# RWKV inverse: units of ten chunks in place of five, with eight projection products behind each

## The diff under test

One unit now holds all ten chunks of a level and direction, its sums spread over two adjacent PSUM banks (4 and 5, or 6 and 7, in turn), five chunks in each. There are 10 units in a round, and eight projection products stand behind each of them, 80 in a round as before. ScalarE's copy and VectorE's sum take both banks in one instruction. The two places where ScalarE takes a gate tile out of PSUM between copies move from units 2 and 11 to units 1 and 5. The products that couple the two 32x32 halves of a chunk, behind the levels, also go over all ten chunks as one unit, since they use the same `HALVES`.

```diff
-        HALVES = ((0, 5), (5, 5))
+        HALVES = ((0, NCH),)
+        HC = NCH // 2
         UNITS, LEV = len(HALVES), 5
...
+        def level_sums(q):
+            b = 4 + 2 * (q % 2)
+            return ps[:, b:b + 2, 0:HC * 3 * BL].rearrange("p b (c l) -> p b c l", c=HC)
+
+        def by_halves(ap):
+            return ap.rearrange("p (b c) l -> p b c l", b=2)
...
                             for c in range(c0, c0 + n):
-                                o = cols(4 + q % 4, n, 3 * BL)[:, c - c0, :]
+                                o = level_sums(q)[:, c // HC, c % HC, :]
...
                             mm.then_inc(sem("inv_sums"), 1)
-                            fill(4)
+                            fill(8)
...
-                            if q == 2:
+                            if q == 1:
                                 take_gate(r, 2)
-                            if q == 11:
+                            if q == 5:
                                 take_gate(r, 3)
                             W("inv_sums", 2 * UNITS * LEV * r + q + 1)
-                            A(X[d][:, c0:c0 + n, 1, 0:w], cols(4 + q % 4, n, 3 * BL)[:, :, 0:w], ACT.Copy).then_inc(sem("inv_copied"), 1)
+                            A(by_halves(X[d][:, c0:c0 + n, 1, 0:w]), level_sums(q)[:, :, :, 0:w], ACT.Copy).then_inc(sem("inv_copied"), 1)
...
-                            V.tensor_tensor(X[d][:, c0:c0 + n, 2, 0:BL], X[d][:, c0:c0 + n, 2, 0:BL], cols(4 + q % 4, n, 3 * BL)[:, :, L:3 * BL],
-                                            ALU.add).then_inc(sem("inv_added"), 1)
+                            T_ = by_halves(X[d][:, c0:c0 + n, 2, 0:BL])
+                            V.tensor_tensor(T_, T_, level_sums(q)[:, :, :, L:3 * BL], ALU.add).then_inc(sem("inv_added"), 1)
```

## The program it belongs to

```python
def step(s, inp):
    r_t, w_t, k_t, v_t, kk_t, a_t = inp
    sa = jnp.einsum('bhvk,bhk->bhv', s, -kk_t)
    s = (s * w_t[:, :, None, :] + sa[..., None] * (kk_t * a_t)[:, :, None, :]
         + v_t[..., None] * k_t[:, :, None, :])
    return s, jnp.einsum('bhvk,bhk->bhv', s, r_t)
```

## The kernel as it stood

| | |
|---|---|
| median of 3 runs | 4439.65 us (4436.41 to 4440.8) |
| profiled execution, its own time | 4442.36 us |
| span of its trace | 4440.5 us |
| mean granted TensorE clock | 0.964 |
| TensorE matmul busy | 4133.5 us, 93% |
| VectorE, ScalarE, GpSimd busy | 1293.5, 528.5, 239.5 us |
| block products of the inverse (line 614) | 12160 records, from 306.9 to 1690.8 us |
| projection products of the RWKV stage (line 552) | 3584 records, 1034.9 us busy |

### Its profile

One profiled execution on the slowest core, in us unless ns is written; L12 is line 12 of the kernel. 1 busy time (PEld: TensorE's weight loads), 2 busy tenths in 40 slices (PEclk: granted clock), 3 DMA queues, 4 the chain that ended last, 5 costly groups with the idle time before them and its releaser, 6 DMA issues. The chain is left out here.

```text
span 4440.5 us, 101627 instructions
## 1 busy us (share of the span) xinstructions
PE 4133.5 (93%) x47537; PEld 2444.1 (55%) x47537; DVE 1293.5 (29%) x2587; ACT 528.5 (12%) x1048; POOL 239.5 (5%) x522
## 2 busy tenths in 40 slices
PE   5999999999999996999999879999959999999995
PEld 2676777677777775777777545544433333333331
DVE  1133351524425142244444531111140111112112
ACT  1022121212212221011111000000010000000001
POOL 1010101101011011000000000000000000000000
PEclk7999999999999997999999989999979999999997
DMA  9221121212111112221212048862169999999997
GB/s 355 66 60 47 54 59 39 64 38 64 47 51 50 49 57 65 59 60 50 61 51 61 22 165 285 277 227 62 66 236 363 382 387 401 391 391 397 390 389 275
DMA packets 414712, 734.04 MB, mean 165 GB/s; under 512 B 16270, under 2 KB 259284, under 8 KB 391380
## 3 DMA queue, kind: packets, MB, share of 16 engines
q1 hardware_dynamic: 405364, 686.12, 43.3%
q0 software_dynamic: 8928, 41.43, 3.3%
HBM read 686.59 MB, written 40.89 MB: 164 GB/s over the span
## 5 line engine op out<-in xcount | busy, mean ns | idle before, releaser
L552 PE MATMUL psR<-hT,slot 128*128 128x320 f32 x3584 | 1034.9, 441 | 6.2 <-PEq L346 6.2
L552 PEld LDWEIGHTS psR<-hT,slot 128*128 128x128 f32 x3584 | 664.4, 190 | 276.2 <-issue 17.5
L1167 PE MATMUL psH<-hT,slot 128*128 128x320 f32 x1536 | 427.8, 437 | 18.7 <-PEq L55 18.7
L1167 PEld LDWEIGHTS psH<-hT,slot 128*128 128x128 f32 x1536 | 288.7, 191 | 135.3 <-issue 20.3
L1167 PE MATMUL psH<-hT,whg 128*128 128x320 f32 x1024 | 283.4, 433 | 0.0
L1458 PE MATMUL psM<-branches,slot 128*128 128x512 f32 x512 | 265.6, 601 | 8.2 <-PEq L55 8.2
L1167 PEld LDWEIGHTS psH<-hT,whg 128*128 128x128 f32 x1024 | 192.4, 190 | 77.1
L2052 DVE SCALAR_TENSOR_TENSOR slot<-slot,psE 128x512 f32<-128x512 f32 (+1 forms) x32 | 16.3, 550 | 584.6 <-ACT slot L2012 584.6
L614 PEld LDWEIGHTS psR<-X 32*32 32x32 f32 x12160 | 133.1, 108 | 83.5 <-issue 82.6
L967 DVE TENSOR_TENSOR X<-X,psR 128x160 f32<-128x160 f32 x128 | 41.1, 321 | 460.9 <-ACT X L846 388.6
L614 PE MATMUL psR<-X 32*32 32x32 f32 (+1 forms) x12160 | 155.5, 200 | 15.1 <-issue 14.9
(11 more groups left out here) (375 smaller groups left out, 4856.2 us busy)
## 6 DMA issues: line engine op xcount, KB each, us to landing
slot<-in_w_in SPq DMA_DIRECT2D x83, 1024.0 KB, 6.0
hT<-in_ada_w SPq DMA_DIRECT2D x64, 1024.0 KB, 8.2
hT<-in_moe_w_gate SPq DMA_DIRECT2D x48, 1024.0 KB, 19.2
branches<-in_moe_w_up SPq DMA_DIRECT2D x48, 1024.0 KB, 18.9
mergedT<-in_moe_w_gate SPq DMA_DIRECT2D x45, 1024.0 KB, 20.8
mergedT<-in_moe_w_down SPq DMA_DIRECT2D x40, 1024.0 KB, 19.8
hT<-in_moe_w_down SPq DMA_DIRECT2D x40, 1024.0 KB, 20.7
branches<-in_moe_w_down SPq DMA_DIRECT2D x40, 1024.0 KB, 23.2
```

Source lines behind the costliest of these rows:

```text
L552: mm = nc.tensor.matmul(ps[:, 2 * (n % 2) + h, 0:HALF], w[n % SLOTS][:, k, :], S["hT"][:, k, h * HALF:(h + 1) * HALF], start=(k == 0), sto ...
L1167: mm = nc.tensor.matmul(ps[:, b + h, 0:HALF], w[i][:, k, :], S["hT"][:, k, h * HALF:(h + 1) * HALF], start=(k == 0), stop=(k == KT - 1))
```

## Forecast, written ahead of the run

TensorE was taken to bound the RWKV stage; 74 fewer changes between product kinds at 0.34 us save 25 us, less about 0.5 us for waits in the last round, giving 4415 us, between 4404 and 4428.

## Timing with the edit

The kernel needs nearly the same time, 0.30% more.

The changed kernel took 4448.86 us (median of 18 runs, 4442.69 to 4459.64); the kernel before, run beside it, 4436.43 us (4430.11 to 4440.8). The ratio is 1.0030, with a 95% interval from 1.0023 to 1.0037: 0.3% slower, where 4415 us, 0.6% under the 4439.65 us measured until then, was forecast.

A forecast was written before the change was run, and what follows sets the result against it.

The forecast's parts named there:

- The forecast of 25 us gained: RWKV inverse, all rounds: 74 fewer changes between block and projection products at 0.34 us each save 25 us.
- the strongest rival: Inverse: bursts of 160 records outrun TensorE's instruction feeding, adding 43 us, giving 4458 us; slower had chance 0.03.
- TensorE bounds the stage: RWKV stage: in the inverse TensorE goes between small block products and projection products without waiting; it sets the end.
- The wider copy and sum expose no wait: Inverse: ScalarE's copy and VectorE's sum stay hidden behind eight projection products (4.3 us), but for some tenths at the end.
- A change between product kinds: Inverse on TensorE: each unit's fixed cost is about 0.34 us, 0.20 in projection products plus 0.14 per block burst.

## Looking back

### Why the prediction was wrong

**The main cause.** A burst of 160 block records, of the small 32x32 products of ten chunks, can have more instructions than TensorE has at hand, and it then stops in the middle until the next piece arrives. TensorE's program comes in pieces of 16,384 bytes, 256 instructions or 128 pairs of weight load and product. In the RWKV stage of both kernels no two pieces were fetched less than 3.3 us apart, and where bursts ran back to back 3.5 to 3.9 us passed from one stop to the next. Five chunks are 80 pairs, 0.8 to 1.0 us, and eight projection records behind them 2.35 us, so 128 pairs last at least 0.8 + 2.35 + 0.5 = 3.6 us and the supply just holds. Ten chunks are 160 pairs in 1.5 to 1.9 us: of 22 units in which two boundaries of pieces fall into the burst or just behind it, 14 stopped, for 0.6 to 2.4 us, and for up to 4.7 us where the fetch met a load of weights. All 17 stops ended 1.2 to 1.5 us after the end of a fetch of instructions. In seven rounds that made 28.6 us of stops in place of 3.6, and 8.5 us more lost to a lower clock, together more than the 25 us that the change saves. With the order of TensorE's instructions put back and all else of the change kept, the kernel took 1.0002 of the time before; with the new order alone, 1.0030, the whole loss. With 64 instructions put in ahead, ten of eleven stops moved to units that counting had named beforehand.

The Trainium skill, "Runtime: NRT & Kernel Launch", section "Instruction fetch mechanics", says that an engine's instructions are refilled in 16 KiB blocks of 256; the traces agree, with 373 packets of 16,384 bytes and all stops at one place modulo 256. The same section calls the cost of crossing such a boundary mostly hidden. For bursts of small products these runs say otherwise: 28.6 us.

**The step that failed.** The forecast of 25 us gained put the feeding of TensorE's instructions at nothing. It was named as the strongest rival, that bursts of 160 records "may outrun the feeding of TensorE's instructions, which nothing here shows for 80", with 43 us as its price, and a slower kernel was given 3 in 100. It cost 25.0 us of stops and 8.5 us of clock, 33.5 us in the trace, more than the gain. What failed was the reading that nothing showed it. The last round of the kernel before has no projection products left behind its later units, so its bursts run together, and there they stop. Its timeline:

```profile
1668.06 2.24 PE L614 MATMUL psR<-X 32*32 32x32 f32 x127 [4.09 <-issue]
1671.58 1.93 PE L614 MATMUL psR<-X 32*32 32x32 f32 x128 [1.27 <-issue]
1675.48 1.92 PE L614 MATMUL psR<-X 32*32 32x32 f32 x127 [1.97 <-issue]
1679.19 1.92 PE L614 MATMUL psR<-X 32*32 32x32 f32 x126 [1.79 <-issue]
1683.10 0.43 PE L614 MATMUL psR<-X 32*32 32x32 f32 x13 [1.99 <-issue]
```

Some 128 records in 1.9 us, then a halt of 1.3 to 2.0 us, four times behind a first one of 4.1: the size of a piece and its supply time (3.5 to 3.9 us from start to start) could be read off. The page had the sum in the idle column of the group, 15.1 us before line 614, 14.9 of them "issue":

```profile
L614 PE MATMUL psR<-X 32*32 32x32 f32 (+1 forms) x12160 | 155.5, 200 | 15.1 <-issue 14.9
```

Set against bursts of 160, these rows make the stop the likely case.

**What was right, point by point.**

- TensorE bounds the stage, and its order sets the end. Yes: only edits to that order or to what feeds it moved the time.
- The wider copy and sum expose no wait. Yes: 0.70 and 0.49 us, over 3.1 us before the next burst starts, and with the old order the kernel that has them is level.
- A change between product kinds costs 0.34 us and 74 of them go, 25 us. The mechanism holds, the size nearly: splitting each run of four projection products into two and two measured 0.31 us a change. In the changed kernel's seven rounds, with 70 of the changes, 25.2 us are left as the saving once stops and clock are taken out; the same sum gives about 22 us where both kernels load a sixteenth of each weight tile, and 18.7 us for the new order alone in the kernel before, so what is left is 0.27 to 0.36 us a change. The gain was made and given back.
- The clock had no term. It cost 8.5 us more than before: after the halt of 2.43 us in round 3 the granted clock fell to 0.53, the level of 1.2 GHz for most of that window, and sixteen projection records took 6.23 us in place of 4.58.

**Two causes; the 17 us took both edits.** Shortening the bursts alone gave 1.0017 (split only where two boundaries fall) or 0.9995 (112 records at most). Holding the tile loads until the inverse's last level gave 1.0005 in the old order, where it bought waits of 7.6 us for late tiles, and 0.9984 in the changed one. Splitting with loads held gave 0.9958, 17 us under the kernel before. With a sixteenth of each tile load, long bursts still stopped for 19.3 us; with full loads in flight, bursts of 112 records stopped for 14.3 us. The effects nearly add: from the changed kernel's 1.0030, splitting took off 0.0013, holding the loads 0.0046, and both 0.0072.

**What stays open.** The profiled execution of the changed kernel is 6.6 us longer than that of before, while the medians differ by 12.4 us. The stops depend on how fetches and loads meet, which differs from run to run; that this is all of the rest was not tested. Why eight of the 22 units with two boundaries ran through, and whether a fetch waits behind a load or is slowed by it, the runs do not show.

### What to carry to other kernels

Before merging bursts of small products on TensorE, count their instructions: a burst that holds a whole 16 KB piece (128 pairs of load and product here) must be expected to stop, as 14 of 22 did here, so spread long products such that 128 pairs in a row last at least the 3.5 us that the supply takes, and longer where weight loads are in flight. Idle time named "issue" inside an unbroken run of one engine's work can be such a stop, and its place modulo 256 instructions tells; a stretch of the kernel before in which the bursts already run together shows its size. A change that saves on an engine's order is worth trying again together with the edit that takes the loads out of its way.

### What the runs showed of the hardware that was not expected

- The place of a stop is fixed in the program, not in time: 107 or 108 modulo 256 for all 22 stops over 0.55 us inside bursts of the first seven rounds of two programs, one of them shifted by 64 instructions.
- A fetch of 16 KB comes later beside a tile's load of 1 MB: TensorE stood for 4.51 us until a fetch that began 0.8 us after such a load had ended, and with the loads cut to a sixteenth or held no stop was over 2.6 us.
- A stop ends with a fetch: 117 of 117 stops in ten traces ended 1.2 to 1.7 us after the end of a packet of instructions.
- A halt of 2.43 us was followed by a stretch at a granted clock of 0.53, so a stop can cost more than its length: in seven rounds 8.5 us of clock on top of 25.0 us of stops. Not every halt did so: behind one of 2.02 us the clock stayed whole.
